# Two-layer decoder trunk: other order in the opening, in the first gather of the expert stage, and in the tail

### What is the reference?

```python
def rmsnorm(x, g):
    xf = x.astype(jnp.float32)
    y = xf * lax.rsqrt(jnp.mean(xf * xf, axis=-1, keepdims=True) + EPS)
    return (y * g.astype(jnp.float32)).astype(x.dtype)
...
    for l in range(DEPTH):
        h = rmsnorm(x, norm_mix[l])
        z = h @ w_in[l]
        x_lru, y_gate, c_q, c_kv, k_rope = jnp.split(z, IN_SPLITS, axis=-1)
...
        q = (rmsnorm(c_q, q_norm[l]) @ w_uq[l]).reshape(B, S, N_HEADS, QK_NOPE + QK_ROPE)
        kv = (rmsnorm(c_kv, kv_norm[l]) @ w_ukv[l]).reshape(B, S, N_HEADS, QK_NOPE + V_HEAD)
...
        x = x + jnp.concatenate([lru_out, attn_out], axis=-1) @ w_out[l]
        h2 = rmsnorm(x, norm_ffn[l])
        if l % 2 == 0:
            j = l // 2
            ffn = swiglu(h2, dense_w_gate[j], dense_w_up[j], dense_w_down[j])
        else:
            j = l // 2
            ffn = moe_swiglu(h2, router_w[j], expert_w_gate[j], expert_w_up[j], expert_w_down[j])
        x = x + ffn
    return rmsnorm(x, norm_final)
```

### Which lines change?

- Opening: the 32 rows of `norm_mix` and `norm_ffn` have a place and a count of their own and are turned ahead of the transposes of `x`; the other 70 rows are turned after the first two tiles of the latents' product, and four of their seven loads go to SyncE's queue. The first half of chunk 0 is rounded in two pieces, and chunk 1 in two, with the steps that scale `x` between them. The exponential, the sine (after the latents' squares) and the logarithm (after chunk 5) move back, as do VectorE's steps on the recurrence constants (after chunk 6).
- First gather of the expert stage: ScalarE re-orders the normed rows by quarters between the two evictions of the gather and issues their stores before it reads the number of jobs; before, it did so between chunk 1 and chunk 3 of job 0.
- Tail: the last `down` product finishes output half 0, then half 1, each with a count of its own; the spreading, adding and squaring go by halves first and blocks of tokens second.

```diff
@@ -150,7 +150,7 @@
         mask = sb("mask", [P, 3 * P])
-        rows = yg[0:102, 3, 0:P]
+        gain_rows, other_rows = yg[0:32, 3, 0:P], yg[0:70, 3, P:2 * P]
         params = sb("params", [P, 102])
@@ -245,7 +245,7 @@
         first_half_lo_made = sem("first_half_lo_made")
-        rows_in = sem("rows_in")
+        gain_rows_in, other_rows_in = sem("gain_rows_in"), sem("other_rows_in")
         pos_in = sem("pos_in")
@@ -368,6 +368,7 @@
 
+        last_half_summed = sem("last_half_summed")
         last_scattered = sem("last_scattered")
@@ -428,8 +429,11 @@
                                    kv_norm.rearrange("l (k p) -> (l k) p", p=P))):
+                if i == 2:
+                    r0 = 0
                 if first <= i < last:
-                    eng.dma_start(rows[r0:r0 + v.shape[0], :], v).then_inc(rows_in, 16)
+                    eng.dma_start((gain_rows if i < 2 else other_rows)[r0:r0 + v.shape[0], :], v
+                                  ).then_inc(gain_rows_in if i < 2 else other_rows_in, 16)
                 r0 += v.shape[0]
@@ -651,6 +655,7 @@
                 sp.dma_start(dst[:, k:k + 1, :], src[:, k:k + 1, :]).then_inc(landed[0], 16)
+            load_rows(sp, 5, 9)
             sp.dma_start(pos_i[:, :], positions.rearrange("o (b p) -> p (o b)", p=P),
@@ -871,9 +876,11 @@
             for b in range(NB):
-                pool.wait_ge(last_squares_summed, 2 * b + 1)
-                step(pool.tensor_scalar(mean[:, b:b + 1], zssq[:, 0, b:b + 1], EPS, None, ALU.add))
-                pool.wait_ge(last_squares_summed, 2 * b + 2)
+                pool.wait_ge(last_squares_summed, b + 1)
+                ins = pool.tensor_scalar(mean[:, b:b + 1], zssq[:, 0, b:b + 1], EPS, None, ALU.add)
+            step(ins)
+            for b in range(NB):
+                pool.wait_ge(last_squares_summed, NB + b + 1)
                 step(pool.tensor_tensor(mean[:, b:b + 1], mean[:, b:b + 1], zssq[:, 1, b:b + 1], ALU.add))
@@ -881,7 +888,7 @@
             step = stepper(act, a_ch)
-            load_rows(act, 0, 9)
+            load_rows(act, 0, 5)
 
@@ -896,10 +903,12 @@
 
-            def first_split(*between):
+            def first_split(second_half, chunk_1):
                 for j in range(4):
-                    if 1 <= j <= 2:
-                        between[j - 1]()
+                    if j == 1:
+                        second_half()
+                    if j == 3:
+                        chunk_1(0)
                     act.wait_ge(input_turned, j + 1)
@@ -929,26 +938,31 @@
                     act.wait_ge(first_half_in, 16)
-                    act.activation(w_hi[:, 0, 0:2 * ZT], raw[:, 0, 0:2 * ZT], ACT.Copy).then_inc(first_half_hi_made, 1)
+                    def first_half(k):
+                        act.activation(w_hi[:, 0, k * ZT:(k + 1) * ZT], raw[:, 0, k * ZT:(k + 1) * ZT],
+                                       ACT.Copy).then_inc(first_half_hi_made, 1)
+
+                    first_half(0)
                     def second_half():
+                        first_half(1)
                         act.wait_ge(landed[0], 32)
...
                     act.wait_ge(params_ready, 1)
-                    first_split(second_half, lambda: hi(first, 1, 4 * ZT))
+                    def chunk_1(k):
+                        act.wait_ge(landed[1], 32)
+                        w = slice(k * 2 * ZT, (k + 1) * 2 * ZT)
+                        ins = act.activation(w_hi[:, 1, w], raw[:, 1, w], ACT.Copy)
+                        ins.then_inc(hi_made if k else first_half_hi_made, 1)
+
+                    first_split(second_half, chunk_1)
+                    chunk_1(1)
                 hi(first, 2)
...
                 square(1)
-                if l == 0:
-
-                    act.activation(lru_c[:, 0, :], params[:, 88:96], ACT.Exp, scale=-1.0).then_inc(softplus_steps, 1)
-                    act.wait_ge(softplus_steps, 1)
-                    act.activation(lru_c[:, 0, :], lru_c[:, 0, :], ACT.Ln, bias=1.0).then_inc(softplus_steps, 1)
-                    act.wait_ge(angles_ready, 1)
-                    act.activation(trig[:], trig_in, ACT.Sin).then_inc(sines_ready, 1)
                 hi(first, 3)
@@ -956,6 +970,11 @@
                 ins.then_inc(latent_squares_summed, 1)
+                if l == 0:
+                    act.wait_ge(params_ready, 2)
+                    act.activation(lru_c[:, 0, :], params[:, 88:96], ACT.Exp, scale=-1.0).then_inc(softplus_steps, 1)
+                    act.wait_ge(angles_ready, 1)
+                    act.activation(trig[:], trig_in, ACT.Sin).then_inc(sines_ready, 1)
                 hi(first, 4, QL // P * N_HEADS * QK)
@@ -965,6 +984,9 @@
                 hi(first, 5, KVL // P * w_ukv.shape[2])
+                if l == 0:
+                    act.wait_ge(softplus_steps, 1)
+                    act.activation(lru_c[:, 0, :], lru_c[:, 0, :], ACT.Ln, bias=1.0).then_inc(softplus_steps, 1)
 
@@ -1095,9 +1117,10 @@
 
-            def first_gathered():
+            def first_gathered(between):
 
                 for k in range(2):
+                    between(k)
                     act.wait_ge(gather_done, k + 1)
@@ -1134,8 +1157,8 @@
 
-                act.wait_ge(used, nth(EXPERT0, PER_JOB, i))
                 for k in range(2):
+                    act.wait_ge(last_half_summed, k + 1)
                     act.activation(y_hi[:, 512 * k:512 * k + 512], bank[2 + k][:], ACT.Copy).then_inc(rows_hi_made, 1)
@@ -1157,21 +1180,22 @@
 
-            first_gathered()
+            first_gathered(permute)
+            store_normed()
             act.wait_ge(jobs_ready, 1)
...
             job_start(act_group_ops(act, 0), lambda c: hi(EXPERT0, c) if c > 2 else None,
-                      lambda: [permute(b) for b in range(NB)], store_normed, lambda: None)
+                      lambda: None, lambda: None, lambda: None)
             with act.Fori(0, last) as i:
...
             last_outputs(last)
-            for b in range(NB):
-                for j in range(2):
+            for j in range(2):
+                for b in range(NB):
                     w = slice(512 * j, 512 * j + 512)
-                    act.wait_ge(last_added, 2 * b + j + 1)
+                    act.wait_ge(last_added, 2 * j + b + 1)
                     act.activation(xn[:, b, w], xs[:, b, w], ACT.Square, scale=1.0 / math.sqrt(D),
@@ -1235,18 +1261,35 @@
                     dve.wait_ge(params_turned, 1)
-                    dve.tensor_copy(params[:], bank[0][:, 0:102]).then_inc(params_ready, 1)
-                    dve.wait_ge(first_half_hi_made, 1)
-                    dve.tensor_tensor(w_lo[:, 0, 0:2 * ZT], raw[:, 0, 0:2 * ZT], w_hi[:, 0, 0:2 * ZT].bitcast(F32),
-                                      ALU.subtract).then_inc(first_half_lo_made, 1)
+                    dve.tensor_copy(params[:, 0:32], bank[3][:, 0:32]).then_inc(params_ready, 1)
+                    def first_half(k):
+                        w = slice(k * ZT, (k + 1) * ZT)
+                        dve.wait_ge(first_half_hi_made, k + 1)
+                        dve.tensor_tensor(w_lo[:, 0, w], raw[:, 0, w], w_hi[:, 0, w].bitcast(F32),
+                                          ALU.subtract).then_inc(first_half_lo_made, 1)
+
+                    first_half(0)
                     def second_half():
+                        first_half(1)
                         dve.wait_ge(hi_made, 1)
...
 
-                    first_split(second_half, lambda: lo(first, 1, 4 * ZT))
+                    def chunk_1(k):
+                        w = slice(k * 2 * ZT, (k + 1) * 2 * ZT)
+                        if k:
+                            dve.wait_ge(hi_made, 2)
+                        else:
+                            dve.wait_ge(first_half_hi_made, 3)
+                        ins = dve.tensor_tensor(w_lo[:, 1, w], raw[:, 1, w], w_hi[:, 1, w].bitcast(F32), ALU.subtract)
+                        ins.then_inc(lo_made if k else first_half_lo_made, 1)
+
+                    first_split(second_half, chunk_1)
+                    chunk_1(1)
                 lo(first, 2)
                 if l == 0:
+                    dve.wait_ge(params_turned, 2)
+                    dve.tensor_copy(params[:, 32:102], bank[2][:, 0:70]).then_inc(params_ready, 1)
                     dve.wait_ge(pos_in, 16)
@@ -1267,13 +1310,6 @@
                     dve.tensor_scalar(trig_in, trig_in, lim, -lim, ALU.min, ALU.max).then_inc(angles_ready, 1)
-                    dve.wait_ge(params_ready, 1)
-                    dve.tensor_scalar(lru_c[:, 1:3, :], params[:, 72:88].rearrange("p (w c) -> p w c", w=2), 0.5, None, ALU.mult)
-                    dve.wait_ge(softplus_steps, 2)
-                    dve.tensor_scalar(lru_c[:, 3, :], lru_c[:, 0, :], -LRU_C / 2, None, ALU.mult)
-                    step(dve.tensor_scalar(lru_c[:, 0, :], lru_c[:, 0, :], -LRU_C / 4, None, ALU.mult))
-                    dve.tensor_copy(dif[:], pos_f[:]).then_inc(lru_constants_ready, 1)
```

(65 more changed lines are left out.)

### Where does the old version spend its time?

One profiled execution on the slowest core, in us unless ns is written; L12 is line 12 of the kernel. 1 busy time (PEld: TensorE's weight loads), 2 busy tenths in 40 slices (PEclk: granted clock), 3 DMA queues, 4 the chain that ended last, 5 costly groups with the idle time before them and its releaser, 6 DMA issues.

```text
span 885.9 us, 12492 instructions
## 1 busy us (share of the span) xinstructions
PE 858.1 (97%) x4225; PEld 715.7 (81%) x4225; DVE 706.6 (80%) x761; ACT 573.4 (65%) x613; POOL 204.8 (23%) x199
## 2 busy tenths in 40 slices
PE   6998999999999999899999999999999999999995
PEld 6996888888888997787878888888788888887874
DVE  5898764554554798778999999998999999989996
ACT  6557453444443638467777777777877777778773
POOL 2233010000000304444932023203211232032401
PEclk9999999999999999999999999999999999999998
DMA  9608485555554452339999999999999999999981
GB/s 313 266 1 280 147 299 191 188 190 190 189 172 125 172 191 96 109 136 348 379 376 386 388 395 383 388 381 386 392 390 386 370 382 392 395 386 386 386 324 48
DMA packets 129295, 250.40 MB, mean 283 GB/s; under 512 B 10614, under 2 KB 51676, under 8 KB 129260
## 3 DMA queue, kind: packets, MB, share of 16 engines
q1 hardware_dynamic: 124960, 236.22, 74.5%
q0 software_dynamic: 2816, 8.95, 2.9%
q10 hardware_dynamic: 1484, 4.77, 1.4%
HBM read 242.04 MB, written 7.86 MB: 282 GB/s over the span
## 4 chain that ended last, share of the span: by engine, by line
PE 89%; DVE 4%; ACT 3%; issue 2%; POOL 1%; DMA 1%; ACTq 0%; POOLq 0%; DVEq 0%
PE bank L1645 28%; PE bank L1647 28%; PE bank L1646 28%; PE bank L1711 1%; DVE w_lo L1187 1%; ACT w_hi L893 1%; ACT pr L1027 1%; PE bank L1668 1%; DMA yg<-in_kv_norm 1%; PE bank L2042 0%; PE bank L1738 0%; ACT act_hi L915 0%; ACTq L432 0%; PE bank L1892 0%; DVE pr L1364 0%
## 5 line engine op out<-in xcount | busy, mean ns | idle before, releaser
L1187 DVE TENSOR_TENSOR w_lo<-raw,w_hi 128x2048 fp32r<-128x2048 f32 (+3 forms) x224 | 516.3, 2315 | 89.1 <-ACT w_hi L893 88.1
L893 ACT ACTIVATE w_hi<-raw 128x2048 fp32r<-128x2048 f32 (+3 forms) x224 | 425.1, 1903 | 96.3 <-PE bank L1647 95.7
L1645 PE MATMUL bank<-w_hi,act_lo 128*128 128x512 f32 (+1 forms) x720 | 285.2, 396 | 5.5 <-DVE act_lo L1389 2.6
L1647 PE MATMUL bank<-w_hi,act_hi 128*128 128x512 f32 (+1 forms) x720 | 280.3, 389 | 0.0
L1646 PE MATMUL bank<-w_lo,act_hi 128*128 128x512 f32 (+1 forms) x720 | 280.0, 389 | 0.0
L1645 PEld LDWEIGHTS bank<-w_hi,act_lo 128*128 128x128 f32 x720 | 135.9, 189 | 37.2 <-issue 7.1
L1647 PEld LDWEIGHTS bank<-w_hi,act_hi 128*128 128x128 f32 x720 | 135.8, 189 | 27.7
L1646 PEld LDWEIGHTS bank<-w_lo,act_hi 128*128 128x128 f32 x720 | 136.0, 189 | 25.3
L1645 PE MATMUL bank<-w_hi,sm_lo 128*128 128x512 f32 (+1 forms) x336 | 134.3, 400 | 0.1
L1647 PE MATMUL bank<-w_hi,sm_hi 128*128 128x512 f32 (+1 forms) x336 | 130.6, 389 | 0.0
L1646 PE MATMUL bank<-w_lo,sm_hi 128*128 128x512 f32 (+1 forms) x336 | 130.0, 387 | 0.0
(11 more groups left out here) (277 smaller groups left out, 757.6 us busy)
## 6 DMA issues: line engine op xcount, KB each, us to landing
raw<-in_expert_w_gate SPq DMA_DIRECT2D x112, 512.0 KB, 5.8
raw<-in_expert_w_up SPq DMA_DIRECT2D x112, 512.0 KB, 7.0
raw<-in_expert_w_down SPq DMA_DIRECT2D x112, 512.0 KB, 6.3
raw<-in_dense_w_gate SPq DMA_DIRECT2D x22, 512.0 KB, 4.1
raw<-in_dense_w_up SPq DMA_DIRECT2D x22, 512.0 KB, 5.0
raw<-in_dense_w_down SPq DMA_DIRECT2D x22, 512.0 KB, 4.4
raw<-in_w_in SPq DMA_DIRECT2D x16, 512.0 KB, 6.5
raw<-in_w_out SPq DMA_DIRECT2D x16, 512.0 KB, 4.6
```

The source lines that it names most:

```text
L893: act.activation(w_hi[:, split_slot(first, c), 0:width], raw[:, raw_slot(first, c), 0:width], ACT.Copy).then_inc(hi_made, 1)
L1187: dve.tensor_tensor(w_lo[:, s, 0:width], raw[:, raw_slot(first, c), 0:width], w_hi[:, s, 0:width].bitcast(F32), ALU.subtract).then_inc(lo_ ...
L1645: pe.matmul(o, a_l, b_h, start=start, stop=False, **k)
L1647: return pe.matmul(o, a_h, b_h, start=False, stop=stop, **k)
```

### How long did it take before?

| | |
|---|---|
| time, median of 3 runs | 887.86 us (887.84 to 888.21) |
| profiled execution: time, span | 887.72 us, 885.9 us |
| TensorE busy | 858.1 us (97%) |
| VectorE busy | 706.6 us (80%) |
| ScalarE busy | 573.4 us (65%) |
| chain that ended last | PE 89%, DVE 4%, ACT 3%, issue 2%, POOL 1%, DMA 1% |
| granted TensorE clock, mean | 0.997 |
| ScalarE's rounding of chunks (line 893): idle before it, and what ended most | 96.3 us, of it 95.7 us TensorE |

### What was expected?

TensorE was taken to bound nearly the whole kernel; 1.6 (opening) + 1.3 (first gather) + 0.4 (tail) = 3.3 us, from 887.86 to 884.5 us, 8 times in 10 between 883.1 and 886.4.

### Did it help?

| | before | changed |
|---|---|---|
| time, median | 888.04 us (6 executions, 887.66 to 891.09) | 882.66 us (6 executions, 882.29 to 884.98) |
| profiled execution: time, span | 887.72 us, 885.9 us | 882.29 us, 880.5 us |
| TensorE busy | 858.1 us | 856.3 us |
| VectorE, ScalarE, GpSimd busy | 706.6, 573.4, 204.8 us | 706.5, 574.0, 207.1 us |

Executions of one kernel differ by up to 5 us: in a later set the changed kernel took from 882.48 us, with a mean granted clock of 0.997, to 887.85 us, with one of 0.991.

A forecast was written before the change was run, and what follows sets the result against it.

The forecast's parts named there:

- two terms of the opening: Opening: first product 1.7 us earlier, from weights landing at 7.63; 0.1 us taken off for the clock and shared loads.
- the opening: Kernel start: norm weights turned first let the first product start at about 10.0, not 11.70; 1.6 us counted.
- The direction: Whole kernel: the change makes it faster, by over 0.2% with chance 0.82.
- the main mechanism: Nearly whole kernel: TensorE, busy 97% of the span, bounds it, so each idle stretch removed should come off the end.
- move into slack: Opening: the sine and logarithm move into ScalarE's slack; no separate gain was counted.
- First gather: Expert stage: re-ordering fits into ScalarE's waits for the gather, so TensorE's wait for chunk 3 goes; 1.3 us.
- its worst case: Late gains rows keep the first product at 11.7; the expert stage gives back half of 1.3 us: 886.8 us.
- Tail: Kernel end: first half's low part runs under the last six matmuls; adds, norm and stores keep their length; 0.4 us.

### Why was the prediction too small: two terms of the opening, and one in the tail?

**The direction held, and so did the main mechanism.** The kernel is bound by TensorE nearly everywhere, and what TensorE gained in the opening was still there 350 us later: 4.10 us ahead when the latents are turned, 4.42 at the router. The forecast was 3.3 us, the measured gain 5.4 us (882.66 against 888.04). In a later set of executions the same two kernels had 886.12 and 888.43 us, a gain of 2.3 us. The forecast lies between the two.

**The step that failed: the opening, forecast at 1.6 us, gave 4.1 in the profiled execution.** The forecast moved the start of the first product 1.7 us ahead and took 0.1 us off for the clock and for shared loads. The main cause of the measured gain is that two things changed together there. The first product started 2.00 us earlier (9.70 against 11.70), and its matmuls of 416 columns started 0.19 us apart and not 0.35, which made 2.1 us more by the time it ended. 416 columns in 0.35 us is the clock's lower level of 1.2 GHz, 0.19 us goes with 2.4 GHz; the record of the granted clock reads 1.00 in both stretches, so here only the pitch shows it. The forecast had set the start by a weight landing at 7.63, which came at 6.93, and had counted the clock as a small loss where it gave 2.1 us. With the opening changed alone the kernel took 886.97 us against 888.97; there the weights landed at 7.97, nine matmuls came 0.35 us apart, and the latents were turned 1.95 us earlier than before.

**A second reading that was wrong: the exponential, logarithm and sine "move into slack".** They did move to a place where they cost nothing, but the place that they left was not slack: it was part of a second chain that ended within 0.5 us of TensorE's. In the kernel before, ScalarE loaded two function tables of 1.28 us each, then rounded chunk 3 (21.61), then squared the latents (23.42); VectorE had the normed latents done at 28.51, and TensorE turned them at 29.03. With the three functions put back into the changed kernel, TensorE was through its products at 24.91, then stood 3.80 us and turned the latents at 29.09; that kernel took 888.12 us against 886.12 for the changed one and 888.43 for the kernel before, in one set. About 1 us of the stall came from parameters that the change brings later, which leaves some 2.8 us of the opening's 4.1 that hang on the move (an estimate). By itself the move won nothing that could be measured: the kernel before with only this move took 889.06 us against 888.43. And the kernel before with matmuls put into TensorE's wait, so that the first matmuls came 0.19 us apart, took 889.84 us against 888.97: what the pitch won was lost in a 1.28 us wait for the normed latents, 0.6 us of it the fill's own delay. The forecast did not name this chain; that the change cut both chains at once was not part of its working.

**Why the clock was high in the changed kernel** is not settled. With a break of 2.95 us put back into its transposes, the first ten matmuls of the product came at the long pitch of 0.35 us; in the four profiles with such a break (2.23 to 2.95 us; the kernel before has 2.39) the product always started low. Without one it mostly started high, but not always: the changed opening, with the same 16 transposes and the same 0.71 us of idle time ahead of the product, also started at the lower level and stayed there from 9.59 to 13.95, and turned the latents at 26.82, 2.2 us earlier than before and not 4.1. With the opening changed alone the product started high and fell to the long pitch at 11.70, with TensorE at work. The Trainium skill, "TensorE: Matmul & The Clock Gate", section "What's actually happening", says that the count of matmuls at the lower clock differs from run to run of one kernel; the traces agree, with 0, 0, 0, 9 and 13 such intervals in the five profiles that have this opening and no break. At the lower clock the forecast of 1.6 us for the opening would have been 0.6 too small; what could not be forecast as a fixed number is the other 2.

**First gather, forecast at 1.3 us, gave 1.25 and lost 1.0 again some 13 us later.** TensorE's 1.29 us wait at chunk 3 went. But VectorE must wait for GpSimd's job list before it builds job 1's selection matrix. In the kernel before the list was done (408.70) when VectorE came to it (410.99); in the changed kernel VectorE stood 1.31 us for it, so that chunk 7 came 0.88 us late. With the wait moved behind that matrix, which reads none of the list's columns, the stall was gone and 0.97 us stayed won to the end of the trace. The list became longer as well: from 395.73 to 408.70 before, from 391.30 to 406.51 in the changed kernel, 2.2 us more. A step of it that takes 0.22 us takes 2.33 or 2.26 us when VectorE is at work on a 2048 wide subtraction, and one more of them fell so. The Trainium skill, "SBUF — State Buffer", section "SBUF: two separate sides", says that a VectorE operation with both inputs in SBUF shuts a GpSimd operation that reads SBUF out until it ends; those rows agree. The forecast had named such a give-back only as a part of its worst case, at half of the gain.

**Tail, forecast at 0.4 us, gave 0.9.** The adds started 5.25 us earlier where TensorE's last expert matmul had been 4.48 us ahead: 0.8 us, as the first half's eviction and low part now run under the last six matmuls and only the second half's (0.69 us of VectorE's time, not 1.29 for both) stands ahead of the adds. Another 0.15 us came because the last four norming steps stood in two pairs with 0.46 us between them and now run in one piece of 2.74 us. The forecast had let the norm keep its length. With first gather and tail changed alone, the kernel took 887.13 us against 888.43, near the 1.0 us that the two leave in the traces.

**The sum.** In the two profiled executions: 4.1 for the opening, 0.3 that appears near 364 us in layer 1's mixer (a product there waited 0.2 us for VectorE and not 0.5; the cause was not looked into), 0.1 for the gather, 0.9 for the tail: 5.4 us.

**What stays open.** Low stretches also come in the two mixers, at about 70 to 80 us (one profile shows a granted clock of 0.51 from 72 to 76 us) and 350 to 360 us (0.79 from 355 to 360 us in another). In the first of these two profiles, of a kernel with the changed opening, TensorE lost 2.1 us there against the changed kernel's first profile. In the first set all six executions of the changed kernel had a mean clock of 0.997 or 0.998; in the later set only one of ten had, against 22 of 31 of the kernel before. The same holds for all later executions, which were on one chip: with the changed opening, whatever else was varied, 39 of 45 had a mean clock below 0.997; of the kernel before it was 22 of 57, and of the three variants whose order ahead of the first product is the old one 15 of 30. So there the lower mean clocks go with the changed opening. Whether the shift of everything behind it by some 4 us brings them about was not tried, and the first six executions speak against a fixed rule. Among executions below 0.997 alone, the changed kernel's median was 886.35 us against 889.89, a gain of 3.5 us.

### What carries over to other kernels?

Before a step of another engine is written down as moved "into slack", follow that engine's own chain to the next place where the bottleneck needs it, at the new, earlier time: here the normed latents were ready at 28.51 and turned at 29.03, so all but 0.5 us of what an opening gains in TensorE alone would be lost there, unless that chain is made earlier too; with the three functions put back, the stall was 3.8 us, about 1 of it of that run's own making. Read the pitch of equal matmuls in the stretch that a change touches, beside the granted clock, and price both levels as two cases with a time each. Where a wait at the head of a stage goes, name the next side chain with a wait in it and its slack: the gain lasts only as far as that.

### What did the runs show of the hardware that was not expected?

- The record of the granted clock reads 1.00 for 11.70 to 16.50 us in the kernel before, where matmuls of 416 columns came 0.35 us apart; from 16.66 on they came 0.19 us apart. With the opening changed alone, a stretch at the long pitch that began at 11.70, in the middle of the product, does show in the record: 0.65 from 12.00 to 16.50 us.
- The same instructions behind the same wait of 0.71 us ran at either level from their first matmul on: the latents were turned at 24.93 us in one execution and at 26.82 in another.
- GpSimd operations of 0.22 us took 2.26 to 2.33 us beside VectorE's long subtractions.
